# Single dots and single units of top-k: another order on VectorE in a transformer block with product-key experts

## The chip, the cores and the metric

The kernel runs on one core of a Trainium2 chip. Its time is device microseconds (us) of one launch; the number that counts is the median of the runs. Before the change it is 1940.72 us (three runs, 1938.71 to 1943.75).

## The reference

One transformer block over 256 tokens of width 2048: a norm, two attentions whose outputs are merged and projected, a residual, and then a layer of product-key experts ("peer"), to which the change belongs:

```python
q  = (xt @ w_query).reshape(T, 8, 256)                      # 8 heads
s1 = einsum('thd,hkd->thk', q[..., :128], sub_keys_1)        # 128 keys on either side
s2 = einsum('thd,hkd->thk', q[..., 128:], sub_keys_2)
v1, i1 = top_k(s1, 16);  v2, i2 = top_k(s2, 16)              # "lists"
cand = v1[..., :, None] + v2[..., None, :]                   # "sums"
top_s, pos = top_k(cand, 16)
eidx = i1*128 + i2 at pos                                    # "end": expert numbers
g = softmax(top_s)                                           # "weights"
# for every token, over 8 x 16 experts:
u = expert_down[ei];  a = gelu(einsum('cd,ced->ce', xi, u))  # "dots"
out = einsum('ce,ced->cd', a * g, expert_up[ei])
```

A final norm follows. All is float32; a row of expert_down or expert_up has 2048 numbers (8 KB).

## The kernel before

Every engine has a program written out by hand, and semaphores tie them together: an engine takes its instructions in the written order, so that one that waits holds up all behind it. PE is TensorE, ACT ScalarE, DVE VectorE; POOL issues the indirect gathers and SP the plain loads.

**Ahead of the experts.** Attention, merge and projections run as 31 blocks of weights in four pieces each. ACT makes the high part of a piece (`hi_piece`, L1524) and DVE the rest (`lo_piece`, L2007). The last four blocks (QRY0 = 27 to NBLK-1 = 30) make the queries, two heads in a block; `evac` copies a block's result out of PSUM, and PE's `key_scores` then gives the scores of these two heads.

**Tokens, slots, pairs.** The 256 tokens are two halves of 128, one token in a partition. Each half has 8 x 16 = 128 slots (head, rank). A pair k is two heads: k = 0 to 3 in half 0, 4 to 7 in half 1. DVE makes the top-k of a pair in four steps: `top_lists` (L2268 to L2278, once for each head), `top_sums` (L2296 and the same searching lines), `topk_end` (L2310 to L2352; eidx, the row numbers that POOL waits for; for the last pair also key_q, L2359) and, after ACT's exponential (`soft_pairs`, L1756), `topk_weights` (L2368 to L2372).

**Dots.** POOL gathers for slot t the 128 rows of expert_down that the tokens need (L1423, 1.0486 MB), t = 0 to 191. Most slots have their dot on DVE (`dot`, L2391) out of a ring of eight buffers (`down_rows`), in the order of t. For 38 slots of half 0 (PE_SLOTS, every third from 9 to 120) the rows go to a ring of four buffers (`pe_rows`) instead: PE transposes them (`turn`, L1109) and multiplies (`products`, L705, xT and rT), and DVE reads the diagonal seven slots later (`diag_dot`, L2417). The products of one such slot wait for the diagonal two such slots before, and the gather into a `pe_rows` buffer waits for the turn of the slot that had it. At slot 45 PE makes the scores of half 1 (`key_scores_1`), which wait until the four pairs' lists of half 0 are read.

**Top-k between the dots.** Dots go in groups of eight. `between(G)` puts top-k steps behind a group: TOPK_PARTS says which (0: both lists of a pair, 1: sums, 2: end). The ends of pairs 1 to 7 stand behind slots 15, 31, 47, 71, 87, 103 and 135.

**Behind slot 127.** `weights_0` on DVE (gelu and softmax, L2468 to L2479) gives half 0's weights; PE transposes them, and ACT starts a chain of 40 blocks (L1812 to L1830) that spreads them over expert numbers. PE makes eight x sets beside that chain (`x_sets`, from its block 8), and DVE copies them (`x_sets_out`, L2398) behind slots 138, 140 to 152; the dots from slot 160 need the first four. When the buffers of the last gathers are free, SP starts the loads of expert_up (`u_raw`, L688), which the last stage multiplies up to the end.

Of the kernel before, what the change touches and what calls it, by code (L numbers as in the profile page):

```python
# [25 lines left out]
ALU = mybir.AluOpType  # L26
ACT = mybir.ActivationFunctionType
AX_X = mybir.AxisListType.X
# [98 lines left out]
GS = 8  # L127
# [17 lines left out]
WARM = 2  # L145
SCORES_1_AT = 45
NUM0_AT = 57
TOPK_PARTS = {(1, 1): 0, (1, 2): 1}
TOPK_PARTS.update({(2 + j // 3, j % 3): 2 + j * 14 // 18 for j in range(18)})
TOPK_PARTS[7, 2] = 16  # L150
SOFT_LAST_AT = 4
LATE_AT = (42, 50, 58, 66, 74, 82)
LATE_FREE = (0, 0, 0, 0, 16, 32)
# [22 lines left out]
def build(nc, x, norm_mix_gain, w_in, nsa_gate_bias, fox_forget_bias, merge_gate_bias, k_cmp_pos, k_cmp_w1,  # L176
          k_cmp_w2, v_cmp_pos, v_cmp_w1, v_cmp_w2, w_up_nsa, w_up_fox, w_out, norm_ffn_gain, peer_w_query,
          peer_sub_keys_1, peer_sub_keys_2, peer_expert_down, peer_expert_up, norm_final_gain, consts, out):
    with ExitStack() as ctx:
# [31 lines left out]
        def const(name, parts=P):  # L211
            lo, hi = CT[name]
            return ct[0:parts, lo:hi]
# [489 lines left out]
        def _(pe):  # L703
# [408 lines left out]
            def products(n_, q):  # L1112

                r = round_of(n_, q)
                pe.wait_ge(rT_done, r + 1)
                if q == 0 and n_ >= 2:
                    pe.wait_ge(diag_done, n_ - 1)
                for k in range(4):
                    last = mm(psum[:, 2 + n_ % 2, 0:P], rT[:, r % ROUNDS, k, :], xT[:, 4 * q + k, :],
                              start=q == 0 and k == 0, stop=q == 3 and k == 3)  # L1120
                last.then_inc(rT_used, 1)
                if q == 3:
                    pe.wait_ge(rT_used, 4 * n_ + 4)
                    pe.sem_inc(dot_ps, 1)
# [360 lines left out]
        def _(act):  # L1485
# [364 lines left out]
            soft_pairs([0])  # L1850
            for r in range(4):
                row_out(r)
            soft_at = {k: TOPK_PARTS[k, 2] for k in range(1, 8)}
            for n_, t in enumerate(PE_SLOTS):
                for k in [k for k in soft_at if GS * soft_at[k] + GS <= t]:
                    soft_pairs([k])
                    del soft_at[k]
                if t == NUM0_AT:
                    lists_out()
                if t == X0_AT:  # L1860
                    for q in range(4):
                        x_groups_out(q)
                for q in range(4):
                    row_out(round_of(n_, q), 4 * n_ + q)
# [80 lines left out]
        def _(dve):  # L1945
# [4 lines left out]
            def seq(ins):  # L1950
                ins.then_inc(dve_seq, 1)
                n[0] += 1

            def settle():

                dve.wait_ge(dve_seq, n[0])
# [47 lines left out]
            def lo_piece(b, p):  # L2004

                dve.wait_ge(hi_done, b * 4 + (p + 1))
                tt(w_lo[:, p % 2], raw[:, p], f32(w_hi[:, p % 2]), ALU.subtract).then_inc(lo_done, 1)  # L2007
# [272 lines left out]
            def top_lists(half, h):  # L2280

                def scores(j):
                    return psum[:, SCORE_BANKS[half][j // 4], (j % 4) * NKEYS:(j % 4 + 1) * NKEYS]
                top16([(scores(2 * h + l), list2[:, 2 * (h % 2) + l, :], val[:, half, h, l, :], ind[:, half, h, l, :])
                       for l in range(2)])
                settle()
                if h % 2 == 1 and (half == 0 or h == PEER_H - 1):
                    V.sem_inc(topk_read, 1)
# [111 lines left out]
            def dot(t):  # L2400

                d, half, slot = ring_at(t), t // SLOTS, t % SLOTS
                dve.wait_ge(down_in[down_slot[d]], 16 * down_turn[d])
                if t == SLOTS:
                    dve.wait_ge(rT_done, X0_ROUND + 4)
                if t == SLOTS + QSLOTS:
                    dve.wait_ge(x_out, 4)
                row_dot(down_rows[down_slot[d]], xn[:, 0, :] if half == 0 else x_b[slot // QSLOTS][:],
                        dots[:, half, slot:slot + 1]).then_inc(down_used, 1)
# [10 lines left out]
            lo_x(KC, None, 2)  # L2420
            lo_x(KC, None, 3)
            lo_piece(QRY0, 2)
            V.tensor_copy(iota16, const("iota").unsqueeze(2).to_broadcast([P, TOPK, 2 * TOPK]))
            lo_piece(QRY0, 3)

# [25 lines left out]
            dot(4)  # L2451
            evac(NBLK - 2)
            lo_piece(NBLK - 1, 1)
            dve.wait_ge(ks_ps, 3)
            top_lists(0, 2)
            lo_piece(NBLK - 1, 2)
            dot(5)
            top_lists(0, 3)
            lo_piece(NBLK - 1, 3)
            dot(6)  # L2460
            dot(7)
            evac(NBLK - 1)
            topk_weights(1, 0, 0, 2)


            def gelu_inner(a, g1, g2):

# [153 lines left out]
                dve.wait_ge(x2_done, 1)  # L2621
                ts(xn[:, 1, OUT_COLS[1]], xres[:, 1, OUT_COLS[1]], rstd[:, i:i + 1], None, ALU.mult).then_inc(y_done, 1)

            def between(G):

                for (k, part), at_ in TOPK_PARTS.items():
                    if at_ + 2 == G and part == 2 and k < 7:
                        topk_weights(k + 1, k // 4, 2 * (k % 4), 2 * (k % 4) + 2)
                for (k, part), at_ in TOPK_PARTS.items():
                    if at_ != G:  # L2630
                        continue
                    half, h = k // 4, 2 * (k % 4)
                    if part == 0:
                        dve.wait_ge(ks_ps, 5 if half == 0 else 6)
                        top_lists(half, h)
                        top_lists(half, h + 1)
                    elif part == 1:
                        top_sums(half, h, h + 2)
                    else:
                        topk_end(half, h, h + 2)  # L2640

            V.tensor_copy(ident_r[:], ident)
            fours = ident.rearrange("p (g t) -> p g t", g=4)
            seq(V.tensor_reduce(quad[:], fours, AX_X, ALU.add))
            seq(tt(sel[:], fours[:, 0], fours[:, 1], ALU.add))
            for g in (2, 3):
                settle()
                seq(tt(sel[:], sel[:], fours[:, g], ALU.add))
            settle()
            V.tensor_copy(sel_r[:], sel[:])  # L2650
            ts(iota_neg[:], iota128[:], -1.0, None, ALU.mult).then_inc(tables_done, 1)
            for G in range(NG):
                for q in range(8 if G == 0 else 0, GS):
                    if G == SPREAD_G and q == 2:
                        dve.wait_ge(numT_done, 1)
                        dve.wait_ge(wT_done, 1)
                    t = GS * G + q
                    if t not in PE_SLOTS:
                        dot(t)
                    if t - DIAG_BEHIND in PE_SLOTS:  # L2660
                        diag_dot(PE_SLOTS.index(t - DIAG_BEHIND))
                    if t in range(X1_DOT, X1_DOT + 16, 2):
                        x_sets_out((t - X1_DOT) // 2)
                    if t == SLOTS + QSLOTS:
                        quad_inner(0)
                    if t == SLOTS + QSLOTS + GS:
                        quad_outer(0)
                between(G)
                if G == SLOTS // GS - 1:
                    weights_0()  # L2670
                if G == NG - 4:
                    topk_weights(8, 1, 6, 8)
# [59 lines left out]
```

## Time and profile before

| | us |
|---|---|
| median of three runs | 1940.72 |
| the profiled execution, its own time | 1938.48 |
| its span, from the first to the last instruction | 1936.7 |
| PE / DVE / ACT / POOL busy | 1811.2 / 1480.8 / 858.4 / 557.5 |
| dots by DVE in half 0 (L2391, xn), 91 of them | 205.9 |
| mean rate of all transfers over the span | 320 GB/s |

Busy shares are averages over stages. In the page's 40 slices (48.4 us each) the transfers run at 410 to 428 GB/s in nearly all from 823 us on, and DVE is at 8 or 9 tenths there; before, PE is the full one. The chain of work that ended last is told by the page as PE 52%, DMA 18%, DVE 18%; by line most of it is L705 (50%), gathers of expert_down (10% and 2%), dots (8%) and loads of expert_up (6%).

### The profile page before, as it was taken

What the parts mean: (1) busy time and instruction counts of PE and PEld (TensorE: products, weight loads), DVE (VectorE), ACT (ScalarE), POOL (GpSimd) and SP (SyncE); (2) the same over time, 40 slices, a digit from 0 to 9 for tenths busy, and PEclk for the clock granted to TensorE, in tenths of its full rate; (3) what the DMA queues carried; (4) which work ended last, traced back from release to release, by engine and by line L of the source; (5) the groups of instructions that cost most, each with busy time, mean ns of one, the idle gap of its engine ahead of it and who ended that gap; (6) DMA issues with size and microseconds to landing.
All of it is one profiled execution on the core that took longest, in us unless ns stands there. A gap on an engine that the chain in (4) does not pass through costs nothing.

```text
span 1936.7 us, 26533 instructions
## 1 busy us (share of the span) xinstructions
PE 1811.2 (94%) x10535; PEld 1497.9 (77%) x10535; DVE 1480.8 (76%) x2071; ACT 858.4 (44%) x1262; POOL 557.5 (29%) x369
## 2 busy tenths in 40 slices
PE   8999999999999989989998877679999999999997
PEld 7979987888899879978887744467677776677665
DVE  5454447544456557899999999999899989899888
ACT  4343336444443453332333399854344433444344
POOL 1302300000000001356566668742332114222211
PEclk9999999999999999999999999989999999999999
DMA  7864550365556746899999999999999999999996
GB/s 263 290 232 153 174 174 23 109 196 184 185 193 218 241 152 232 326 410 426 413 425 426 426 413 415 398 365 416 426 427 427 428 428 427 427 427 427 427 426 235
DMA packets 144725, 620.26 MB, mean 320 GB/s; under 512 B 9680, under 2 KB 24288, under 8 KB 86512
## 3 DMA queue, kind: packets, MB, share of 16 engines
q0 software_dynamic: 46352, 336.11, 41.8%
q1 hardware_dynamic: 95760, 280.05, 38.9%
q10 hardware_dynamic: 2512, 2.75, 0.4%
q8 instruction: 64, 1.05, 0.2%
q14 instruction: 37, 0.30, 0.0%
HBM read 616.77 MB, written 2.10 MB: 320 GB/s over the span
## 4 chain that ended last, share of the span: by engine, by line
PE 52%; DMA 18%; DVE 18%; issue 7%; ACT 3%; POOL 2%; DVEq 0%; ACTq 0%; POOLq 0%
PE psum L705 50%; DMA late_rows<-in_peer_expert_down_dram,eidx 10%; DVE down_rows L2391 8%; DMA u_raw<-in_peer_expert_up_dram 6%; DVE late_sum L2549 2%; DMA down_rows<-in_peer_expert_down_dram,eidx 2%; POOL down_rows L1423 2%; DVE u_lo L2528 1%; PE psum L1109 1%; POOL pe_rows L1423 0%; PE psum L723 0%; ACT oh L1822 0%; ACT w_hi L1524 0%; DVE c_b L2558 0%; ACT u_hi L1876 0%
## 5 line engine op out<-in xcount | busy, mean ns | idle before, releaser
L2007 DVE TENSOR_TENSOR w_lo<-raw,w_hi 128x2048 fp32r<-128x2048 f32 x124 | 286.1, 2307 | 329.2 <-ACT w_hi L1524 329.0
L1423 POOL DMA_INDIRECT down_rows<-in_peer_expert_down_dram,eidx x155 | 273.4, 1764 | 619.8 <-DVE eidx L2352 516.8
L1524 ACT CAST w_hi<-raw 128x2048 fp32r<-128x2048 f32 x124 | 236.8, 1910 | 394.4 <-PE psum L705 391.0
L705 PE MATMUL psum<-act_both,w_hi 128*128 128x256 f32 (+1 forms) x1664 | 387.1, 318 | 0.0
L1876 ACT CAST u_hi<-u_raw 128x2048 fp32r<-128x2048 f32 x112 | 214.3, 1914 | 357.7 <-DMA u_raw<-in_peer_expert_up_dram 352.3
L705 PE MATMUL psum<-act_both,w_lo 128*128 128x256 f32 x1088 | 305.0, 280 | 0.0
L705 PEld LDWEIGHTS psum<-act_both,w_hi 128*128 128x128 f32 x1664 | 276.0, 191 | 23.3 <-issue 0.6
L2528 DVE TENSOR_TENSOR u_lo<-u_raw,u_hi 128x2048 fp32r<-128x2048 f32 x112 | 258.2, 2305 | 0.0
L2391 DVE CUSTOM_DVE_ANT_0 down_rows<-down_rows,xn 128x2048 f32<-128x2048 f32 x91 | 205.9, 2288 | 8.7 <-DMA down_rows<-in_peer_expert_down_dram,eidx 8.1
L705 PEld LDWEIGHTS psum<-act_both,w_lo 128*128 128x128 f32 x1088 | 206.9, 190 | 0.0
L705 PE MATMUL psum<-w_hi,act_both 128*128 128x512 f32 x640 | 201.8, 393 | 0.2 <-DVE w_lo L2007 0.2
L705 PE MATMUL psum<-u_hi,c_hi 128*128 128x512 f32 x448 | 185.2, 413 | 10.7 <-DVE c_b L2558 7.8
L705 PE MATMUL psum<-xT,rT 128*128 128x128 f32 x1216 | 164.1, 284 | 21.2 <-DVE dots L2417 13.1
L705 PE MATMUL psum<-u_hi,c_lo 128*128 128x512 f32 x448 | 175.6, 392 | 0.0
L705 PEld LDWEIGHTS psum<-xT,rT 128*128 128x128 f32 x1216 | 150.3, 196 | 30.1 <-ACT rT L1843 17.7
L1843 ACT COPY rT<-psum 128x512 f32<-128x512 f32 x152 | 86.3, 588 | 187.1 <-PE psum L1109 180.5
L1423 POOL DMA_INDIRECT late_rows<-in_peer_expert_up_dram,eidx x64 | 90.3, 1411 | 246.0 <-DVE late_sum L2549 210.0
L2391 DVE CUSTOM_DVE_ANT_0 late_rows<-late_rows,xn 128x2048 f32<-128x2048 f32 x63 | 144.1, 2289 | 17.3 <-DMA late_rows<-in_peer_expert_down_dram,eidx 16.2
L2549 DVE SCALAR_TENSOR_TENSOR late_sum<-late_rows,gw,late_sum 128x2048 f32<-128x2048 f32 x62 | 145.4, 2345 | 2.0 <-DMA late_rows<-in_peer_expert_up_dram,eidx 0.8
L2391 DVE CUSTOM_DVE_ANT_0 down_rows<-down_rows,x_b 128x2048 f32<-128x2048 f32 x64 | 143.3, 2287 | 2.5 <-DMA down_rows<-in_peer_expert_down_dram,eidx 1.7
L1423 POOL DMA_INDIRECT late_rows<-in_peer_expert_down_dram,eidx x63 | 77.8, 1234 | 219.8 <-DVE keep L2391 184.8
L705 PEld LDWEIGHTS psum<-w_hi,act_both 128*128 128x128 f32 x640 | 121.0, 189 | 25.9 <-DVE w_lo L2007 0.6
(352 smaller groups left out, 3032.7 us busy)
## 6 DMA issues: line engine op xcount, KB each, us to landing
u_raw<-in_peer_expert_up_dram SPq DMA_DIRECT2D x128, 1024.0 KB
raw<-in_w_in_dram SPq DMA_DIRECT2D x76, 1024.0 KB, 5.0
raw<-in_w_out_dram SPq DMA_DIRECT2D x16, 1024.0 KB, 4.9
raw<-in_peer_w_query_dram SPq DMA_DIRECT2D x16, 1024.0 KB, 5.1
raw<-in_w_up_nsa_dram SPq DMA_DIRECT2D x8, 1024.0 KB, 5.1
raw<-in_w_up_fox_dram SPq DMA_DIRECT2D x8, 1024.0 KB, 5.0
cmp_w<-in_k_cmp_w_dram SPq DMA_DIRECT2D x4, 1024.0 KB, 10.6
cmp_w<-in_v_cmp_w_dram SPq DMA_DIRECT2D x4, 1024.0 KB, 10.7
```

The lines of the kernel that those rows point to most:

```text
L705: return nc.tensor.matmul(*a, skip_group_check=True, **k)
L1109: ins = nc.tensor.transpose(psum[:, r % 2, k * P:(k + 1) * P], src[:, (k0 + k) * P:(k0 + k + 1) * P], ident)
L1423: nc.gpsimd.indirect_dma_start(rows[:], None, table, bass.IndirectOffsetOnAxis(ap=eidx[:, half, slot:slot + 1], axis=0)).then_inc(landed, 16)
L1524: nc.scalar.copy(w_hi[:, p % 2], raw[:, p]).then_inc(hi_done, 1)
L1843: nc.scalar.copy(dst.rearrange("p k t -> p (k t)"), psum[:, r % 2, :]).then_inc(rT_done, 1)
L1876: nc.scalar.copy(u_hi[:, m % 2, :], u_raw[i % 4][:]).then_inc(u_hi_done, 1)
L2007: tt(w_lo[:, p % 2], raw[:, p], f32(w_hi[:, p % 2]), ALU.subtract).then_inc(lo_done, 1)
L2391: return V.tensor_tensor_reduce(out=rows[:], in0=rows[:], in1=x_, scale=1.0, scalar=0.0, op0=ALU.mult, op1=ALU.add, accum_out=out)
L2528: tt(u_lo[i % 4][:], u_raw[i % 4][:], f32(u_hi[:, m % 2, :]), ALU.subtract).then_inc(u_lo_done, 1)
L2549: ins = stt(late_sum[:], late_rows[r][:], w, late_sum[:], ALU.mult, ALU.add)
```

## The change

Nothing that is computed changes; the instructions of DVE stand in another order, and a few on PE and ACT follow it.

- In the last query block the dots 5 to 8 stand ahead of the first list of pair 1 (`top_lists(0, 2)`); its second list goes behind dot 10, its sums behind 11, its end behind 14, and the softmax weights of pair 0 behind slot 16.
- The small tables (`ident_r`, `quad`, `sel`, `sel_r`, `iota_neg`) go from ahead of the loop to the first query block, behind `lo_piece(QRY0, 2)`.
- Each of the 24 units of pairs 2 to 7 (first list, second list, sums, end) has a slot of its own, 4 or 5 apart: 19, 23, 28, 32 for pair 2, and so on to 111, 115, 120, 124 for pair 7. The weights of a pair follow 16 slots behind the end of the next one.
- Two waits follow: the second PE slot's products wait for the lists of pair 1, and ACT's exponentials stand ahead of the first PE slot behind the pair's end.

```diff
-TOPK_PARTS = {(1, 1): 0, (1, 2): 1}
-TOPK_PARTS.update({(2 + j // 3, j % 3): 2 + j * 14 // 18 for j in range(18)})
-TOPK_PARTS[7, 2] = 16
+TOPK_AT = {(1, LISTS, 1): 10, (1, SUMS): 11, (1, END): 14}
+TOPK_AT.update({u: 19 + 23 * j // 5 for j, u in enumerate(
+    (k, *part) for k in range(2, 8) for part in ((LISTS, 0), (LISTS, 1), (SUMS,), (END,)))})
+FIRST_DOTS = 9
...
+                if q == 0 and n_ == 1:
+                    pe.wait_ge(topk_read, 2)
...
-            soft_at = {k: TOPK_PARTS[k, 2] for k in range(1, 8)}
+            soft_at = {k: TOPK_AT[k, END] for k in range(1, 8)}
...
-                for k in [k for k in soft_at if GS * soft_at[k] + GS <= t]:
+                for k in [k for k in soft_at if soft_at[k] < t]:
...
             lo_piece(NBLK - 1, 1)
+            dot(5)
+            lo_piece(NBLK - 1, 2)
+            dot(6)
+            dot(7)
+            lo_piece(NBLK - 1, 3)
+            dot(8)
             dve.wait_ge(ks_ps, 3)
             top_lists(0, 2)
-            lo_piece(NBLK - 1, 2)
-            dot(5)
-            top_lists(0, 3)
-            lo_piece(NBLK - 1, 3)
-            dot(6)
-            dot(7)
             evac(NBLK - 1)
-            topk_weights(1, 0, 0, 2)
...
+            def behind_dot(t):
+
+                if t == 2 * GS:
+                    topk_weights(1, 0, 0, 2)
+                for (k, *part), at_ in TOPK_AT.items():
+                    half, h = k // 4, 2 * (k % 4)
+                    if part[0] == END and at_ + 2 * GS == t and k < 7:
+                        topk_weights(k + 1, half, h, h + 2)
+                    if at_ != t:
+                        continue
+                    if part[0] == LISTS:
+                        dve.wait_ge(ks_ps, k + 2 if half == 0 else 6)
+                        top_lists(half, h + part[1])
+                    elif part[0] == SUMS:
+                        top_sums(half, h, h + 2)
+                    else:
+                        topk_end(half, h, h + 2)
...
-                between(G)
+                    behind_dot(t)
                 if G == SLOTS // GS - 1:
                     weights_0()
```

The first place is DVE's program at the end of the last query block. `down_rows_110`, `_111` and `_112` hold the dots 6, 8 and 5, `_102` dot 7, `_103` dot 10; MAX and MAX_INDEX on psum are a list. Before:

```order
433 L2007 TENSOR_TENSOR w_lo<-raw,w_hi 128x2048
434 L2391 ISA down_rows_112,dots<-down_rows_112,xn 128x2048
...
436 L2268 MAX val<-psum 128x8 x2
...
443 L2007 TENSOR_TENSOR w_lo<-raw,w_hi 128x2048
444 L2391 ISA down_rows_110,dots<-down_rows_110,xn 128x2048
...
446 L2391 ISA down_rows_102,dots<-down_rows_102,xn 128x2048
...
448 L2036 COPY qT<-psum 128x512
449 L2368 TENSOR_REDUCE small<-gw_122 128x2
...
452 L2642 CAST ident_r<-ct 128x128
```

And with the change, from dot 5 to dot 11:

```order
432 L2395 ISA down_rows_112,dots<-down_rows_112,xn 128x2048
...
434 L2011 TENSOR_TENSOR w_lo<-raw,w_hi 128x2048
435 L2395 ISA down_rows_110,dots<-down_rows_110,xn 128x2048
...
437 L2395 ISA down_rows_102,dots<-down_rows_102,xn 128x2048
...
439 L2011 TENSOR_TENSOR w_lo<-raw,w_hi 128x2048
440 L2395 ISA down_rows_111,dots<-down_rows_111,xn 128x2048
...
442 L2272 MAX val<-psum 128x8 x2
...
449 L2040 COPY qT<-psum 128x512
450 L2395 ISA down_rows_103,dots<-down_rows_103,xn 128x2048
...
452 L2272 MAX val<-psum 128x8 x2
...
459 L2395 ISA down_rows_106,dots<-down_rows_106,xn 128x2048
```

A list, the weights and the tables left the stretch ahead of the copy qT and right behind it, and dot 8 came in ahead of it; the second list stands between dots 10 and 11.

The second place is DVE's program at slot 127 and `weights_0` (whose first instruction is the one on pabf from dots). `gw_123<-top` is the first instruction of pair 7's end, and dots with `x_b_150` are those of half 1. Before:

```order
965 L2391 ISA down_rows_105,dots<-down_rows_105,xn 128x2048
...
967 L2417 ISA diag,dots<-psum,ct 128x128
...
969 L2391 ISA down_rows_107,dots<-down_rows_107,xn 128x2048
...
973 L2391 ISA down_rows_102,dots<-down_rows_102,xn 128x2048
...
977 L2468 TENSOR_TENSOR pabf<-dots 128x128
...
982 L2391 ISA down_rows_103,dots<-down_rows_103,x_b_150 128x2048
...
996 L2391 ISA down_rows_102,dots<-down_rows_102,x_b_150 128x2048
...
998 L2310 TENSOR_TENSOR gw_123<-top 128x32
...
1017 L2359 TENSOR_TENSOR key_q_137<-key_176,quad 128x128 x2
```

And with the change:

```order
965 L2395 ISA down_rows_105,dots<-down_rows_105,xn 128x2048
...
967 L2421 ISA diag,dots<-psum,ct 128x128
...
969 L2314 TENSOR_TENSOR gw_123<-top 128x32
...
988 L2363 TENSOR_TENSOR key_q_137<-key_176,quad 128x128 x2
...
990 L2395 ISA down_rows_107,dots<-down_rows_107,xn 128x2048
...
994 L2395 ISA down_rows_102,dots<-down_rows_102,xn 128x2048
...
998 L2480 TENSOR_TENSOR pabf<-dots 128x128
...
1003 L2395 ISA down_rows_103,dots<-down_rows_103,x_b_150 128x2048
```

The whole end of pair 7 moved from behind eight dots of half 1 to three dots ahead of `weights_0`.

## Rows read from the trace of the kernel before

**Rows 1.** Windows: PE, PEld, DVE, ACT, POOL busy, granted clock, DMA share, GB/s.

```profile
850.00:860.00 10.00, 9.46 (x79) 8.73 (x77) 9.83 (x27) 3.16 (x7) 8.61 (x5) 1.00 0.96 353
...
940.00:950.00 10.00, 9.61 (x84) 9.21 (x83) 9.77 (x14) 3.72 (x7) 6.51 (x4) 1.00 0.97 388
950.00:960.00 10.00, 9.22 (x77) 8.43 (x76) 9.03 (x30) 3.42 (x6) 7.16 (x6) 1.00 1.01 397
960.00:1110.00 150.00, 135.08 (x1087) 126.35 (x1086) 140.80 (x343) 48.43 (x87) 96.97 (x63) 0.98 1.01 426
...
1330.00:1900.00 570.00, 559.48 (x2253) 401.27 (x2253) 521.28 (x483) 234.42 (x336) 146.27 (x114) 1.00 1.01 425
```

**Rows 2.** Timeline of PE and of POOL in the dots of half 0.

```profile
845.29 1.61 PE L705 MATMUL psum<-xT,rT 128*128 128x128 f32 x8 [4.47 <-DVE dots L2417]
...
915.27 1.82 PE L705 MATMUL psum<-keysT,qT 128*32 128x128 f32 x51
...
850.10 2.70 POOL L1423 DMA_INDIRECT pe_rows<-in_peer_expert_down_dram,eidx  x1 [7.83 <-PE psum L1109]
...
942.30 1.49 POOL L1423 DMA_INDIRECT pe_rows<-in_peer_expert_down_dram,eidx  x1 [5.49 <-PE psum L1109]
```

**Rows 3.** Waits of PE, 840 to 915 us: us in total, times, longest.

```profile
PE psum L705 <- DVE dots L2417: 7.5, 3, 4.5
```

**Rows 4.** Timeline of DVE: slot 103, slot 127, the end of pair 7, x set 0.

```profile
1049.55 2.29 DVE L2391 CUSTOM_DVE_ANT_0 down_rows<-down_rows,xn 128x2048 f32<-128x2048 f32 x1 [1.40 <-DMA down_rows<-in_peer_expert_down_dram,eidx]
...
1109.73 2.29 DVE L2391 CUSTOM_DVE_ANT_0 down_rows<-down_rows,xn 128x2048 f32<-128x2048 f32 x1
...
1131.83 0.19 DVE L2310 TENSOR_TENSOR gw<-top 128x32 f32<-128x32 f32 x1
...
1137.75 2.29 DVE L2391 CUSTOM_DVE_ANT_0 down_rows<-down_rows,x_b 128x2048 f32<-128x2048 f32 x1
...
1146.64 0.69 DVE L2398 COPY x_b<-psum 128x512 f32<-128x512 f32 x1 [2.18 <-PE psum L705]
```

**Rows 5.** Timeline of SP: the first load of expert_up behind the gathers.

```profile
1274.17 2.18 SPq L688 DMA_DIRECT2D u_raw<-in_peer_expert_up_dram  x4
```

**Rows 6.** Timeline of DVE, 807 to 845 us: start, length, line, operation, [idle before].

```profile
807.56 0.49 DVE L2268 MAX8 val<-psum 128x8 f32<-128x128 f32 x2
...
810.57 2.29 DVE L2007 TENSOR_TENSOR w_lo<-raw,w_hi 128x2048 fp32r<-128x2048 f32 x1
...
819.24 0.69 DVE L2036 COPY qT<-psum 128x512 f32<-128x512 f32 x1 [1.96 <-PE psum L705]
821.40 0.19 DVE L2368 TENSOR_REDUCE small<-gw 128x2 f32<-128x32 f32 x1 [1.47 <-ACT gw L1756]
...
822.05 0.23 DVE L2642 CAST ident_r<-ct 128x128 fp32r<-128x128 f32 x1
...
823.28 0.45 DVE L2296 TENSOR_TENSOR cand<-val 128x128 f32<-128x128 f32 x2
...
826.48 2.29 DVE L2391 CUSTOM_DVE_ANT_0 down_rows<-down_rows,xn 128x2048 f32<-128x2048 f32 x1
...
837.55 0.19 DVE L2310 TENSOR_TENSOR gw<-top 128x32 f32<-128x32 f32 x1
...
842.64 2.29 DVE L2391 CUSTOM_DVE_ANT_0 down_rows<-down_rows,xn 128x2048 f32<-128x2048 f32 x1
...
844.85 0.29 DVE L2417 CUSTOM_DVE_ANT_0 diag<-psum,ct 128x128 f32<-128x128 f32 x1
```

**Rows 7.** Timeline of POOL: gathers issued beside a list, and beside a dot.

```profile
807.96 0.94 POOL L1423 DMA_INDIRECT down_rows<-in_peer_expert_down_dram,eidx  x1 [7.15 <-PE psum L705]
...
829.05 2.75 POOL L1423 DMA_INDIRECT pe_rows<-in_peer_expert_down_dram,eidx  x1 [4.67 <-DVE dots L2391]
```

**Rows 8.** Timeline of DVE in the first query block.

```profile
738.09 2.29 DVE L2007 TENSOR_TENSOR w_lo<-raw,w_hi 128x2048 fp32r<-128x2048 f32 x1 [3.17 <-ACT w_hi L1524]
```

**Rows 9.** Waits of DVE, 819 to 1112 us, the largest sum.

```profile
DVE down_rows L2391 <- DMA down_rows<-in_peer_expert_down_dram,eidx: 5.8, 3, 2.6
```

More of the change, by code:

```diff
@@ L147 @@
 NUM0_AT = 57
-TOPK_PARTS = {(1, 1): 0, (1, 2): 1}
-TOPK_PARTS.update({(2 + j // 3, j % 3): 2 + j * 14 // 18 for j in range(18)})
-TOPK_PARTS[7, 2] = 16
+LISTS, SUMS, END = "lists", "sums", "end"
+TOPK_AT = {(1, LISTS, 1): 10, (1, SUMS): 11, (1, END): 14}
+TOPK_AT.update({u: 19 + 23 * j // 5 for j, u in enumerate(
+    (k, *part) for k in range(2, 8) for part in ((LISTS, 0), (LISTS, 1), (SUMS,), (END,)))})
+FIRST_DOTS = 9
 SOFT_LAST_AT = 4
@@ L2422, in _ @@
             lo_piece(QRY0, 2)
+            V.tensor_copy(ident_r[:], ident)
+            fours = ident.rearrange("p (g t) -> p g t", g=4)
+            seq(V.tensor_reduce(quad[:], fours, AX_X, ALU.add))
+            seq(tt(sel[:], fours[:, 0], fours[:, 1], ALU.add))
+            for g in (2, 3):
+                settle()
+                seq(tt(sel[:], sel[:], fours[:, g], ALU.add))
+            settle()
+            V.tensor_copy(sel_r[:], sel[:])
+            ts(iota_neg[:], iota128[:], -1.0, None, ALU.mult).then_inc(tables_done, 1)
             V.tensor_copy(iota16, const("iota").unsqueeze(2).to_broadcast([P, TOPK, 2 * TOPK]))
@@ L2622, in final_1 @@
                 ts(xn[:, 1, OUT_COLS[1]], xres[:, 1, OUT_COLS[1]], rstd[:, i:i + 1], None, ALU.mult).then_inc(y_done, 1)
[L2624 to L2630, printed above, removed]
-                        continue
[L2632 to L2637, printed above, removed]
+            def behind_dot(t):
[6 more added lines that the diff above has]
+                    if at_ != t:
+                        continue
+                    if part[0] == LISTS:
+                        dve.wait_ge(ks_ps, k + 2 if half == 0 else 6)
+                        top_lists(half, h + part[1])
+                    elif part[0] == SUMS:
                         top_sums(half, h, h + 2)
@@ L2640, in between @@
                         topk_end(half, h, h + 2)
[L2642 to L2651, printed above, removed]
             for G in range(NG):
-                for q in range(8 if G == 0 else 0, GS):
+                for q in range(GS):
                     if G == SPREAD_G and q == 2:
@@ L2657, in _ @@
                     t = GS * G + q
+                    if t < FIRST_DOTS:
+                        continue
                     if t not in PE_SLOTS:
```

## The prediction, on record before the changed kernel ran

> **What bounds the kernel now.** I read the slices of the page first (transfers at 410 to 428 GB/s in nearly all from 823 us on), then windows by stage, then the waits of DVE, PE and POOL inside the dots of half 0, then the timelines at both ends of that stage. In the windows [rows 1] the last stage moves 425 GB/s from 1330 to 1900 us, and the gathers of 960 to 1110 us run at 426. A gather of 1.0486 MB takes 1.0486/0.426 = 2.46 us, and while every buffer is refilled in time the dots of half 0 can't end before the last of their gathers has landed. The moment at which a gather lands at this pace I call the front.
>
> The front is held up in two places [rows 1]: 353 instead of 426 GB/s in 850 to 860 us (10 x 73/426 = 1.7 us lost), 388 and 397 in 940 to 960 us (0.9 + 0.7 = 1.6 us). Together 3.3 us. At both a gather into `pe_rows` had waited for PE's turn, 7.83 and 5.49 us [rows 2], and PE was late because its products waited for DVE's diagonals: 7.5 us in three waits before slot 45 [rows 3], the longest 4.47 us [rows 2].
>
> At the stage's end DVE stands on the front: slot 103's dot waits for its rows and starts at 1049.55; 24 gathers on, the front is at 1049.55 + 24 x 2.456 = 1108.5, and slot 127's dot starts at 1109.73, 1.2 us behind it [rows 4]. Behind that, `weights_0` starts ACT's chain, and DVE waits at x set 0 (2.18 us at 1146.64), which comes out of that chain [rows 4]. From there to the first load of expert_up at 1274.17 [rows 5] it is DVE's dots that release the buffers, and the last stage is transfers at full rate. So the end moves with the start of `weights_0`. I call its shift w: earlier if the gathers land sooner, later if DVE falls further behind them.
>
> **What the change costs, step by step.** One row of each kind gives the durations: a dot 844.85 - 842.64 = 2.21 us, a list 810.57 - 807.56 = 3.0, sums 826.48 - 823.28 = 3.2, an end 842.64 - 837.55 = 5.1, weights 822.05 - 821.40 = 0.65, tables 823.28 - 822.05 = 1.2 [rows 6]; the last end, with key_q, 1137.75 - 1131.83 = 5.9 [rows 4].
>
> *Last query block.* A list (3.0) leaves, a dot (2.2) comes. The copy qT waits 1.96 us for PE [rows 6], so DVE has room, and PE sets when it ends, at 819.93. Nothing in the sum. What can cost is the gathers' issue. POOL issues one in 0.94 us beside a list and in 2.75 beside a dot [rows 7], and at 807.96, where the stream starts, a dot will now run instead of the list: the stream may start up to 1.8 us later. Bounds 0 and 1.8; I take 0, because the fourth of these gathers waits for the last `lo_piece` anyway, which now runs about 0.8 us sooner. The upper end is rival C.
> The Trainium skill, "SBUF — State Buffer", section "Who interferes with whom", says that while VectorE runs an operation that takes the port it shares with GpSimd, GpSimd can't write the descriptors of its DMAs. The trace agrees as far as 0.94 against 2.75 us goes; by the rule in full the sum would be 1.8 us larger.
>
> *Tables.* 1.2 us go to where DVE waits 3.17 us for ACT [rows 8]: hidden, at worst 1.2 us on the first query block if that cover were gone.
>
> *From 819.93 to the first diagonal.* Before: 844.85 - 819.93 = 24.9 us. Now dots 10 and 11 (4.4), a list (3.0), sums (3.2), dots 13 and 14 (4.4), an end (5.1), dot 16 (2.2): 22.3. The diagonal comes 2.6 us sooner, and PE's wait of 4.47 shrinks by as much. Up to slot 25 DVE now does the weights and one list each behind 19 and 23 (6.65 us), where before both lists and the sums stood behind 23 (9.2): it is 2.6 + 2.55 = 5.1 us ahead of its old place. PE, 2.6 sooner itself, loses its second wait (1.5). By slot 40 the lead is about 4.9 (sums 3.2, weights 0.65, an end 5.1 and a list 3.0, against weights, an end and two lists), so of the third wait some 0.7 stays. PE reaches the scores of half 1 at 915.27 [rows 2] about 4.9 us sooner. Both late gathers then start 2.6 and 4.9 us sooner, more than the 1.7 and 1.6 us that their dips lost. I take both dips as filled: the front gains 3.3 us. Bounds: 0 (another buffer comes late in their place) and 3.3 (no more is lost there).
>
> *Single units between the dots.* Three slots cost DVE two dots and a diagonal of 0.2, 4.63 us, and the front 7.37, so DVE makes up 2.74 us in three slots, 0.91 in one. An end of 5.1 behind slot 106 is down to 0.5 at 111; the first list there makes it 3.5, which is gone by 115; the second list there is gone by 119. DVE is on the front at slot 119.
>
> *Pair 7's end.* From the start of dot 119 to that of dot 127 DVE now does 7 dots (119, 121 to 126; 15.5), the sums (3.2), two diagonals (0.4), weights (0.65) and the end (5.9): 25.7 us. The front moves 8 x 2.456 = 19.6 us. Dot 127 starts 6.1 us behind the front; before 1.2. This costs 4.9 us ahead of `weights_0`. Bounds: 2.7 (if dot 119 started a whole dot ahead of what I take) and 5.9 (the whole end).
>
> *Behind `weights_0`.* The 5.9 us that left the dots of half 1 are not won: the first dots of half 1 end sooner, but x set 0 comes from the chain, 34 us behind the start of `weights_0` either way (1146.64 less 1112.2, which is dot 127's start, 2.2 and a diagonal), and DVE's wait of 2.18 there [rows 4] becomes about 8.1. From x set 0 on everything stands as before.
>
> *Waits added.* The second PE slot's products wait for the list behind dot 10, done near 825 us (819.93 + 2.2 + 3.0), while PE's first turns of that ring come later: nothing. ACT's exponentials stand ahead of the first PE slot behind an end; behind them on ACT wait that slot's copies, but its products wait for a diagonal that DVE does behind the same end anyway, so nothing is lost.
>
> The sum: w = +4.9 - 3.3 = +1.6 us. The profiled execution takes 1938.48 us and would take 1940.1; it lies 2.24 us under the median, so against the runs shown I forecast 1940.72 + 1.6 = **1942.3 us**.
>
> **Rivals.**
>
> A, slower: the dips stay or multiply. Its place is the `pe_rows` ring: a gather waits for the turn of the slot that had its buffer, PE for a diagonal, and DVE now has a unit behind every fourth or fifth slot, each of which can stand ahead of a diagonal. For it: three such waits in 75 us [rows 3]. Against: the lead of 2.6 to 5 us, and no dip at all in 150 us that hold the same units [rows 1]. Price: with the two old dips in place the 4.9 us of pair 7's end stand alone, 1945.6; every further dip adds 1.7. It decides from the third dip on: above 1946.5.
>
> B, faster: DVE takes what it needs out of its waits. Between 819.93 and `weights_0` it waited 1.47 us for ACT [rows 6] and 5.8 for gathers [rows 9], about 7.3. Its work there changes by + 3.0 (list) + 5.9 (end) - 1.2 (tables) - 2.2 (dot 8) = +5.5. If these waits all went, w = 5.5 - 7.3 = -1.8: 1938.9; with pair 7's end wholly hidden and the front's gain kept, w = -3.3: 1937.4. For it: the waits stand in the table. Against: waits for gathers end with the front, and the added work comes last, where nothing can be made up in advance.
>
> C, the stream of gathers starts 1.8 us late at 808 us, because its first issue falls beside a dot [rows 7]: the front gains 1.5 instead of 3.3, w = 3.4, 1944.1. For it: the two rows. Against: the fourth gather's own wait covers part of it.
>
> D, the query block: the rows of dots 6 to 8 have not landed, the last `lo_piece` stands behind them, and PE's block ends later by what is left of a dot, some 2.2 us on top of the forecast: 1944.5. Against: DVE itself waits 1.96 us for PE there.
>
> **How the numbers follow.** Chances: forecast 0.52, A 0.2, B 0.15, C 0.08, D 0.05. What a measurement of this kernel can tell from no change is about 0.3%, 5.8 us: faster is below 1934.9, slower above 1946.5. B ends at 1937.4 by its own price; half of its share is left for a gain beyond that: 0.08. Of A about half lies at three dips or more: 0.1. The rest, 0.82, is no change. The range takes in B and A up to its third dip, with 1.4 us on the low side for the spread of the runs: 1936.0 to 1946.5.
>
> **What would show it.** In the profile of the changed kernel: the copy qT of the last query block still ends near 819.9 us; PE's waits for diagonals before slot 45 sum to about 2.6 instead of 7.5 us; windows 850 to 860 and 940 to 960 us stand at 420 GB/s or more; slot 127's dot starts near 1111.3 although its rows landed some 6 us before, with pair 7's end three dots ahead of it; the wait at x set 0 is near 8 us; the first load of expert_up comes near 1275.8. The prediction is wrong if the dips stay (A), if slot 127's dot starts before 1108 (B), or if the wait at x set 0 does not grow: then the 5.9 us are won behind it, and the time falls to about 1936.

## The result

The changed kernel is slower by about a quarter of a per cent: 1945.51 us median (1942.92 to 1950.64, 20 runs) against 1940.61 us (20 runs) for the one before, ratio 1.0028, 95% interval 1.0021 to 1.0034. That is +4.9 us, where +1.6 was forecast. The time is inside the range, 1.0 us under its end.

The profiled execution took 1944.61 us (1938.48 before). The windows of the two dips, as in [rows 1]:

```profile
850.00:860.00 10.00, 9.37 (x80) 8.84 (x79) 9.86 (x26) 3.64 (x7) 6.72 (x5) 1.00 1.02 429
...
940.00:950.00 10.00, 8.93 (x76) 8.36 (x74) 9.36 (x27) 2.92 (x8) 8.47 (x5) 1.00 1.00 396
950.00:960.00 10.00, 9.38 (x80) 8.74 (x78) 8.22 (x21) 3.74 (x7) 6.52 (x4) 1.00 1.00 410
```

The first dip is gone (429 against 353 GB/s). Most of the second is still there: 10 x 30/426 + 10 x 16/426 = 1.1 us lost, where it was 1.6 before.

VectorE at the end of half 0 and behind it, as in [rows 4]: slot 119's dot, the end of pair 7, the dots 125 and 127, the start of `weights_0`, x set 0.

```profile
1088.02 2.29 DVE L2395 CUSTOM_DVE_ANT_0 down_rows<-down_rows,xn 128x2048 f32<-128x2048 f32 x1
...
1103.36 0.18 DVE L2314 TENSOR_TENSOR gw<-top 128x32 f32<-128x32 f32 x1
...
1109.27 2.29 DVE L2395 CUSTOM_DVE_ANT_0 down_rows<-down_rows,xn 128x2048 f32<-128x2048 f32 x1
...
1113.69 2.29 DVE L2395 CUSTOM_DVE_ANT_0 down_rows<-down_rows,xn 128x2048 f32<-128x2048 f32 x1
...
1116.30 0.29 DVE L2480 TENSOR_TENSOR pabf<-dots 128x128 f32<-128x128 f32 x1
...
1150.59 0.69 DVE L2402 COPY x_b<-psum 128x512 f32<-128x512 f32 x1 [8.08 <-PE psum L707]
```

In the kernel before, `weights_0` started here:

```profile
1112.35 0.29 DVE L2468 TENSOR_TENSOR pabf<-dots 128x128 f32<-128x128 f32 x1
```

From slot 119's dot to slot 127's it is 1113.69 - 1088.02 = 25.67 us, of which the end takes 5.91. Dot 127 starts 3.96 us later than in [rows 4], `weights_0` and x set 0 come 3.95 later, and the wait at x set 0 has grown from 2.18 to 8.08 us. The first load of expert_up, as in [rows 5], is 4.05 us later:

```profile
1278.22 2.44 SPq L690 DMA_DIRECT2D u_raw<-in_peer_expert_up_dram  x4
```

So some 4 us of the loss are there when `weights_0` starts. From this load to the end it is 664.2 us, before 662.5; in the twelve profiles of this study it is 662.2 to 665.4 in no order with the edits. One reading of it in the changed kernel's profile is the window 1600 to 1700 us, with a granted clock of 0.97 where the kernel before has 1.00. I don't count this difference as the change's.

### The profile page after: what moved, and what is told of

It reads as the page before. It is cut to its first block, busy times and chain, and to the rows that moved or that the text cites. A ratio compares the mean times of both kernels' runs of the same rounds, so it can differ in the third digit from the quotient of the medians.

```text
span 1942.4 us, 26550 instructions
## 1 busy us (share of the span) xinstructions
PE 1810.3 (93%) x10535; PEld 1499.5 (77%) x10535; DVE 1481.2 (76%) x2071; ACT 857.3 (44%) x1262; POOL 577.9 (30%) x369
## 4 chain that ended last, share of the span: by engine, by line
PE 65%; DVE 13%; DMA 13%; issue 4%; ACT 3%; POOL 1%; DVEq 0%; ACTq 0%
PE psum L707 62%; DVE down_rows L2395 7%; DMA u_raw<-in_peer_expert_up_dram 6%; DMA late_rows<-in_peer_expert_down_dram,eidx 6%; PE psum L1111 2%; DMA down_rows<-in_peer_expert_down_dram,eidx 2%; POOL down_rows L1427 1%; DVE u_lo L2540 1%; ACT rT L1847 1%; PE psum L725 0%; ACT oh L1826 0%; ACT w_hi L1528 0%; DVE late_sum L2561 0%; DVE w_lo L2011 0%; ACT u_hi L1880 0%
## 5 line engine op out<-in xcount | busy, mean ns | idle before, releaser
L1427 POOL DMA_INDIRECT down_rows<-in_peer_expert_down_dram,eidx x155 | 282.0, 1819 | 622.9 <-DVE eidx L2356 516.9
L707 PEld LDWEIGHTS psum<-xT,rT 128*128 128x128 f32 x1216 | 150.3, 196 | 22.4 <-ACT rT L1847 14.9
L1427 POOL DMA_INDIRECT late_rows<-in_peer_expert_up_dram,eidx x64 | 94.4, 1476 | 243.8 <-DVE late_sum L2561 206.2
L1427 POOL DMA_INDIRECT late_rows<-in_peer_expert_down_dram,eidx x63 | 86.9, 1380 | 210.4 <-DVE keep L2395 174.7
```

The lines of the kernel that those rows point to most:

```text
L707: return nc.tensor.matmul(*a, skip_group_check=True, **k)
L1427: nc.gpsimd.indirect_dma_start(rows[:], None, table, bass.IndirectOffsetOnAxis(ap=eidx[:, half, slot:slot + 1], axis=0)).then_inc(landed, 16)
```

## Reading the profiles on one scale

Executions differ by up to 5 us in the stages ahead of the experts (807.5 to 812.4 us at the point named next). All numbers in this table therefore count from the first gather that waits for PE near 808 us ([rows 7], at 807.96 there). "Landed" is the end of the last packet of slot 127's gather, worked out by counting the packets that the trace holds (128 to a gather; an estimate, since the count does not tell a late packet of this gather from an early one of the next); "lag" is from there to the start of its dot. A gather reports its end by sixteen semaphore updates, and "reported" is the last of the sixteen that the trace has for slot 127.

| kernel | landed | reported | dot 127 | lag | `weights_0` | wait at x set 0 | first load | ratio to before, 95% |
|---|---|---|---|---|---|---|---|---|
| before | 298.8 | 301.6 | 301.8 | 3.0 | 304.4 | 2.2 | 466.2 | |
| changed | 297.5 | 299.6 | 305.7 | 8.2 | 308.3 | 8.1 | 470.3 | 1.0028 (1.0021 to 1.0034) |
| e1 | 297.6 | 300.7 | 300.9 | 3.3 | 303.5 | 1.9 | 465.5 | 0.9990 (0.9981 to 0.9999) |
| e2 | 299.0 | 300.9 | 301.6 | 2.6 | 310.0 | 8.0 | 471.6 | 1.0018 (1.0009 to 1.0027) |
| e3 | 296.5 | 298.4 | 298.7 | 2.2 | 301.3 | 1.9 | 463.4 | 0.9988 (0.9979 to 0.9997) |
| e4 | 296.8 | 299.9 | 300.1 | 3.3 | 302.7 | 2.1 | 464.9 | 1.0001 (0.9990 to 1.0013) |
| e5 | 295.1 | 298.7 | 298.9 | 3.8 | 301.5 | 2.2 | 463.5 | 0.9994 (0.9985 to 1.0004) |
| e6 | 298.3 | 300.5 | 301.1 | 2.8 | 303.7 | 1.8 | 465.4 | 1.0014 (1.0004 to 1.0023) |
| e6 again | 297.7 | 300.3 | 300.8 | 3.1 | 303.4 | 2.0 | 465.0 | 1.0003 (0.9993 to 1.0013) |
| e7 | 296.7 | 299.5 | 303.0 | 6.3 | 305.6 | 8.1 | 467.3 | 1.0022 (1.0010 to 1.0034) |
| e8 | 296.7 | 299.1 | 299.1 | 2.4 | 301.7 | 6.7 | 463.7 | 0.9984 (0.9975 to 0.9993) |
| e9 | 296.2 | 298.2 | 298.5 | 2.3 | 301.2 | 6.9 | 463.0 | 0.9984 (0.9975 to 0.9993) |

Where a dot near slot 127 waits for its rows (dot 118 in the changed kernel, e1 and e5, dot 127 in e8), it starts 0.02 us behind the last update. So the dots go by "reported", which comes 1.9 to 3.6 us behind "landed"; a lag of 2 to 4 us is mostly this and not arrears of DVE. Where the pair's end does not stand close ahead, dot 127 starts 0.0 to 0.7 us behind "reported"; in the changed kernel it is 6.1, in e7 3.4.

In every row the first load follows `weights_0` by 161.6 to 162.1 us, whether x set 0 was waited for 2 or 8 us. That is the prediction's rule, that the end moves with `weights_0`, over all the edits. The medians follow the first load to within 2 us, except in the first twelve runs of e6 and in e7, whose medians stand 3 to 4 us above what their profiles show; differences of that size are read from this table and not from the ratios.

## The experiments

**e1: the end of pair 7 back behind slot 135, all else as changed.**

```diff
+TOPK_AT[7, END] = 135
```

> The changed kernel with only pair 7's end back behind slot 135 (as in the kernel before). Theory (the end ahead of weights_0 is the loss): slot 127's dot stood 8.2 us behind the landing of its rows, of which 5.9 us is this end; without it the lag is the smallest that a dot has, about 2.3, and weights_0 starts at about 1116.3 - 5.9 = 1110.4 us, 2 us sooner than in the kernel before (1112.35), since the rows land 1.3 us sooner and the lag is 0.7 smaller. Time about 1938.6 us, 2 below the kernel before. x set 0 waits about 2.2 us again. Rival 1 (the single units between the dots are the loss): weights_0 stays near 1116, time near 1945. Rival 2 (the later start of the gathers in the query block is the loss): the same, near 1945.

Measured 1937.98 us, ratio 0.9990. Dot 127, `weights_0` and x set 0:

```profile
1109.05 2.28 DVE L2396 CUSTOM_DVE_ANT_0 down_rows<-down_rows,xn 128x2048 f32<-128x2048 f32 x1
...
1111.66 0.29 DVE L2481 TENSOR_TENSOR pabf<-dots 128x128 f32<-128x128 f32 x1
...
1145.62 0.69 DVE L2403 COPY x_b<-psum 128x512 f32<-128x512 f32 x1 [1.85 <-PE psum L708]
```

One moved unit turns the loss into a small gain. The rows land as in the changed kernel (297.6), the lag falls from 8.2 to 3.3 us: both rivals fall, since single units and the query block are all still there. `weights_0` is 1.3 us later than expected: the rows, though landed at the same time, are reported 1.1 us later than in the changed kernel (300.7 against 299.6), and dot 127 starts 0.2 behind that. The median falls by more than `weights_0` (about 7.4 us from the changed kernel, by the two ratios, against 4.8), within the scatter of the medians.

**e2: the kernel before, with only the end of pair 7 ahead of `weights_0`.**

```diff
-TOPK_PARTS[7, 2] = 16
+TOPK_PARTS[7, 2] = 15
```

> The kernel before with only pair 7's end moved from behind slot 135 to behind slot 127, ahead of weights_0. Theory: weights_0 starts 5.9 us later, 1118.2 us; x set 0 waits 2.2 + 5.9 = 8.1 us, as in the changed kernel; nothing of the 5.9 us comes back, time about 1946.5 us. Rivals 1 and 2: the end is hidden or comes back behind x set 0, time within 1.5 us of 1940.6.

Measured 1943.90 us, ratio 1.0018 (+3.5 us, 1.7 to 5.2). Dot 127, the end, `weights_0`, x set 0:

```profile
1114.09 2.29 DVE L2391 CUSTOM_DVE_ANT_0 down_rows<-down_rows,xn 128x2048 f32<-128x2048 f32 x1
...
1116.51 0.19 DVE L2310 TENSOR_TENSOR gw<-top 128x32 f32<-128x32 f32 x1
...
1122.44 0.28 DVE L2468 TENSOR_TENSOR pabf<-dots 128x128 f32<-128x128 f32 x1
...
1156.64 0.69 DVE L2398 COPY x_b<-psum 128x512 f32<-128x512 f32 x1 [8.00 <-PE psum L705]
```

The end alone makes the loss: `weights_0` is 5.6 us later (310.0 against 304.4), the first load 5.4, and x set 0 shows the same 8 us of wait. The median says 3.5 us, and 5.4 lies just beyond its interval; from what, these runs don't tell.

**e3: e1, with a list beside the gathers at 808 us.**

```diff
             dot(6)
-            dot(7)
-            lo_piece(NBLK - 1, 3)
-            dot(8)
             dve.wait_ge(ks_ps, 3)
             top_lists(0, 2)
+            lo_piece(NBLK - 1, 3)
+            dot(7)
+            dot(8)
```

> As e1_end7_back, and in the last query block the first list of pair 1 stands behind dot 6 and ahead of the last lo_piece (dots 7 and 8 behind that), so that a list and not a dot runs beside the gathers issued from 808 us on. Theory: these three gathers are issued in about 0.94 us each instead of 2.62, 1.94 and 1.89, their rows land 1 to 1.9 us sooner, as in the kernel before, and all that follows moves by about 1.1 us: weights_0 at about 1109.3 us, time about 1937.5. Rival (the issue's time does not matter, the stream is held by the buffers): no shift against e1, weights_0 within 0.3 us of it.

Measured 1938.38 us, ratio 0.9988. POOL in the changed kernel, where a dot and then `lo_piece` run beside these three gathers:

```profile
807.95 2.62 POOL L1427 DMA_INDIRECT down_rows<-in_peer_expert_down_dram,eidx  x1 [5.34 <-PE psum L707]
810.88 1.94 POOL L1427 DMA_INDIRECT down_rows<-in_peer_expert_down_dram,eidx  x1 [0.30 <-issue]
813.12 1.89 POOL L1427 DMA_INDIRECT down_rows<-in_peer_expert_down_dram,eidx  x1 [0.30 <-issue]
```

and in e3, with the list beside the first two and `lo_piece` beside the third:

```profile
809.15 0.94 POOL L1428 DMA_INDIRECT down_rows<-in_peer_expert_down_dram,eidx  x1 [5.34 <-PE psum L708]
810.40 0.94 POOL L1428 DMA_INDIRECT down_rows<-in_peer_expert_down_dram,eidx  x1 [0.30 <-issue]
811.64 3.05 POOL L1428 DMA_INDIRECT down_rows<-in_peer_expert_down_dram,eidx  x1 [0.30 <-issue]
```

From slot 16 to slot 127 the rows land 1.1 to 1.4 us sooner than in e1, `weights_0` starts 2.2 sooner (the rest of it because the reports come closer behind the landing, 1.9 us against 3.1). So the stream's start is held by the issue of the first gathers, and this was rival C of the prediction. The median did not resolve it against e1.

**e4: e1, with the x groups of PE (32 multiplications with xn, 3.7 us in one piece) ahead of slot 69 instead of 51.**

```diff
-X0_AT = 51
+X0_AT = 69
```

> As e1_end7_back, and PE makes the x groups ahead of slot 69 instead of slot 51, so that they no longer stand six slots behind the scores of half 1. Theory (the second dip comes from two pieces of other PE work, 5.9 and 3.7 us, too close for PE to recover 0.6 us a PE slot): gathers land without a step above 2.75 us between slots 60 and 66, the windows 940 to 960 us stand at 420 GB/s or more, and all later rows land about 1.1 us sooner than in e1_end7_back; time about 1937. Rival (the dip comes from DVE's diagonals): the dip stays and nothing moves.

Measured 1940.87 us, ratio 1.0001. The windows of the second dip in e1:

```profile
940.00:950.00 10.00, 8.90 (x75) 8.33 (x75) 9.25 (x27) 3.19 (x7) 8.46 (x5) 1.00 0.99 391
950.00:960.00 10.00, 9.37 (x80) 8.74 (x79) 8.22 (x19) 3.90 (x7) 6.79 (x5) 1.00 1.01 414
```

and in e4:

```profile
940.00:950.00 10.00, 9.38 (x79) 8.98 (x80) 9.86 (x27) 3.90 (x9) 7.91 (x5) 1.00 1.01 424
950.00:960.00 10.00, 9.46 (x79) 8.76 (x78) 9.54 (x27) 3.02 (x6) 8.35 (x6) 1.00 1.01 425
```

The dip is gone, with DVE's order as it was and with PE at the scores of half 1 only 0.3 us sooner than in the kernel before (107.0 us behind the first gather, against 107.3). So the dip needs two pieces of PE's other work (scores of half 1 and x groups) that stand close together, and it isn't made by diagonals alone. The rows land 0.8 us sooner, `weights_0` starts 0.8 sooner than in e1; the median doesn't show it.

**e5: e3 and e4 together.**

> e3_list_at_808 and e4_x0_later together (pair 7's end behind slot 135, the first list of pair 1 beside the gathers at 808 us, the x groups ahead of slot 69). Theory: the gains add: from the first gather of the stream, slot 127's rows land 3 to 3.5 us sooner than in the kernel before (298.7 us), weights_0 starts about 300.5 us behind it (304.4 before), time about 1936.5. Rival (DVE, not the gathers, then sets slot 127): the rows land sooner but weights_0 moves by less than 2 us against the kernel before.

Measured 1939.50 us, ratio 0.9994. The rows land 3.7 us sooner than in the kernel before, a little more than expected, but `weights_0` (301.5) is no sooner than in e3 (301.3): the lag is 3.8 us. The theory's 300.5 missed by 1 us, and the rival's "less than 2 us" did not come either (2.8 won). Against e3 the landing won 1.3 and the report nothing (298.7 against 298.4); the dot starts 0.2 us behind the report in both. So DVE's own work, the rival's reason, is not shown to set slot 127: dot 118 still waits 0.56 us for its rows, whose report comes 3.8 us behind their landing, and from there DVE goes at the pace of the gathers. Why the report lags more in some profiles than in others these runs don't tell.

**e6, twice: e1, with the units of pairs 2 to 7 in the old groups.**

```diff
+TOPK_PARTS = {}
+TOPK_PARTS.update({(2 + j // 3, j % 3): GS * (2 + j * 14 // 18) + GS - 1 for j in range(18)})
+for (k_, part_), t_ in TOPK_PARTS.items():
+    TOPK_AT.update({(k_, LISTS, 0): t_, (k_, LISTS, 1): t_} if part_ == 0 else {(k_, (None, SUMS, END)[part_]): t_})
+TOPK_AT[7, END] = 135
```

> As e1_end7_back, but the units of pairs 2 to 7 stand in groups behind the slots at which they stood in the kernel before (both lists together, often with the sums); only the query block, pair 1 and the tables are as changed. Theory: the first dip stays filled (its diagonal still comes 2.3 us sooner), so the rows land about 0.7 us sooner than in the kernel before from 860 us on, the second dip stays as before, the lag at slot 127 is 3.0 as before: weights_0 about 1111.6, time about 1939.9, 1.3 above e1. Rival 1 (single units are a loss): faster than e1, by 1 us or more.

> e6_groups once more, because its runs spread from 1938.55 to 1946.74 us, wider than those of the others, while its profile shows weights_0 303.7 us behind the first gather of the stream, 0.7 sooner than in the kernel before. Theory (single units are worth about 1 us by way of the second dip): time 1939 to 1940, and the profile as before. Rival (groups cost more than single units in most executions): time near 1943 again, and a profile whose gathers show further steps.

Measured 1943.17 us (1.0014), then 1940.93 (1.0003). The profiles agree with each other: rows landed at 298.3 and 297.7, `weights_0` at 303.7 and 303.4, nothing later than in e1 by more than 0.7 us. So spreading the units is worth under 1 us at `weights_0`. The median of the first twelve runs stands 3 to 4 us above what their own profile shows, and I can't say from what.

**e7: as changed, the units 22/5 slots apart; pair 7's end behind slot 120.**

```diff
-TOPK_AT.update({u: 19 + 23 * j // 5 for j, u in enumerate(
+TOPK_AT.update({u: 19 + 22 * j // 5 for j, u in enumerate(
```

> The changed kernel with the units of pairs 2 to 7 a little closer (22/5 slots apart instead of 23/5): pair 7's sums stand behind slot 115 and its end behind slot 120, still ahead of weights_0, seven slots before it instead of three. Theory (DVE makes up 0.91 us a slot, and only what it can't make up before slot 127 is lost): of the end's 5.9 us some 5.5 are made up by slot 127 (six dots and three diagonals take 13.9 us while seven gathers take 17.2, and the lag may end at its least), so weights_0 starts 3.5 to 5 us sooner than in the changed kernel measured from the first gather of the stream (308.35 us there), 303.5 to 305; x set 0 still waits about 8 us, which costs nothing. Time about 1938 to 1940, as e1_end7_back. Rival (any end ahead of weights_0 costs its whole length): weights_0 within 1 us of the changed kernel's, time about 1945.

Measured 1945.67 us, ratio 1.0022. Dot 119, the end, the dots 121 and 127:

```profile
1089.55 2.29 DVE L2395 CUSTOM_DVE_ANT_0 down_rows<-down_rows,xn 128x2048 f32<-128x2048 f32 x1
1091.77 0.19 DVE L2314 TENSOR_TENSOR gw<-top 128x32 f32<-128x32 f32 x1
...
1097.67 2.28 DVE L2395 CUSTOM_DVE_ANT_0 down_rows<-down_rows,xn 128x2048 f32<-128x2048 f32 x1
...
1111.37 2.29 DVE L2395 CUSTOM_DVE_ANT_0 down_rows<-down_rows,xn 128x2048 f32<-128x2048 f32 x1
```

A miss: `weights_0` starts 2.8 us sooner than in the changed kernel, where 3.5 to 5 were expected and the rival had less than 1. I had let DVE make up 0.9 us a slot up to 127. But the last PE slot is 120. From 121 on every slot is a dot: (1111.37 - 1097.67)/6 = 2.28 us a slot with its two diagonals, against 2.46 for a gather, 0.2 won a slot. Besides, the sums behind slot 115 had left dot 119 a lag of 4.3 us, 2 more than in the changed kernel, before the end began. The lag at slot 127 fell only to 6.3 us. The median is the rival's 1945, some 3 us above what this profile (the fastest of the ten runs) shows by its first load; that stays open.

**e8: the same with 21/5, the end behind slot 115.**

> The changed kernel with the units of pairs 2 to 7 closer still (21/5 slots apart): pair 7's end stands behind slot 115, ahead of weights_0 as before. e7_closer taught that DVE makes up little behind slot 120: no PE slot comes after it, so each slot has a dot of DVE and only some 0.2 us is won. Theory: of the end's 5.9 us the five slots 116 to 120 take back 4.5 and the seven behind them 1.4, so the lag at slot 127 is within 1 us of its least (dot 127 starts 2.3 to 3.5 us behind the landing, 8.2 in the changed kernel, 6.4 in e7_closer), weights_0 starts 301.5 to 303.5 us behind the first gather of the stream, 5 to 7 sooner than in the changed kernel; time about 1938. Rival (the closer units make DVE late for diagonals earlier on, and the gathers pay): new steps above 2.75 us among the gathers of slots 70 to 120, weights_0 above 305.

Measured 1937.30 us, ratio 0.9984. Dot 127, `weights_0`, x set 0:

```profile
1106.64 2.29 DVE L2395 CUSTOM_DVE_ANT_0 down_rows<-down_rows,xn 128x2048 f32<-128x2048 f32 x1 [0.17 <-DMA down_rows<-in_peer_expert_down_dram,eidx]
...
1109.26 0.29 DVE L2480 TENSOR_TENSOR pabf<-dots 128x128 f32<-128x128 f32 x1
...
1143.54 0.69 DVE L2402 COPY x_b<-psum 128x512 f32<-128x512 f32 x1 [6.66 <-PE psum L707]
```

Dot 127 waits for its rows again, the lag is down to 2.4, and `weights_0` starts at 301.7, 6.6 us sooner than in the changed kernel. The end still stands ahead of `weights_0`; it costs nothing that shows once the slots 116 to 120, two of them PE's, lie behind it too. No step above 2.62 us among the gathers of slots 70 to 120: the rival falls.

**e9: e8 with the list as in e3.**

> e8_closer_still with the first list of pair 1 beside the gathers at 808 us (as in e3_list_at_808). Theory: rows land 1.3 us sooner throughout, weights_0 about 1 us sooner than in e8_closer_still, time about 1937. Rival: DVE, not the gathers, sets slot 127 there, and weights_0 stays.

Measured 1936.61 us, the lowest median here, ratio 0.9984 (3.1 us faster than before, 1.4 to 4.9). Rows 0.5 us sooner than in e8 and `weights_0` 0.5 sooner; e8's own stream had started sooner than the other kernels with a dot at 808 us (slot 16 landed at 14.1 against 14.9 to 15.3; with the list 13.5 to 13.7), so the expected 1.3 were not to be had.

## Why the prediction came out as it did

The time lies in the range, but the change is 4.9 us where 1.6 was forecast: the loss was sized well, the gain was not.

**Right: that the end moves with `weights_0`, and that the end of pair 7 is the loss.** The lag at slot 127 grew by 8.2 - 3.0 = 5.2 us, forecast 4.9; from dot 119 to dot 127 it is 25.67 us, forecast 25.7. The 5.9 us taken from the dots of half 1 were not won: 8.08 us at x set 0, forecast 8.1. e1 and e2 show it from both sides. Counted from the report of slot 127's rows instead of their landing, dot 127 stood 0.2 us behind and now stands 6.1: then the loss is the whole end, the upper bound, and the gain is 2.0 us instead of the 1.3 below. Both splits leave the same 4 us, and the scatter of the reports does not let one profile of each decide between them.

**Mis-sized: the front's gain.** The term was 3.3 us; the rows of slot 127 land 298.8 - 297.5 = 1.3 us sooner. Two parts failed.

The first is "Bounds 0 and 1.8; I take 0" for the gathers' issue in the query block. It is 1.1: the first gather takes 2.62 us to issue instead of 0.94, slot 16 lands 1.1 us later, and the fourth gather's own wait did not cover it. With a list there instead (e3) the rows come 1.1 us sooner or more. This was rival C, held at 0.08, and it came true for two thirds of its price, inside the likeliest case.

The second is "I take both dips as filled". The first dip was filled; of the second, 1.1 us stayed (396 and 410 GB/s, where the prediction asked for 420). PE was to be 4.9 us sooner at the scores of half 1 and was 1.5 sooner (913.77 against 915.27 [rows 2]). PE's waits for diagonals did fall, from 7.5 us in three [rows 3] to

```profile
PE psum L707 <- DVE dots L2421: 2.1, 1, 2.1
```

but PE's way shows two new delays. Turns of the slots 12, 33 and 36 in the kernel before:

```profile
833.09 1.04 PE L1109 MATMUL psum<-ct,pe_rows 128*128 128x128 f32 x8
...
887.17 1.04 PE L1109 MATMUL psum<-ct,pe_rows 128*128 128x128 f32 x8
...
893.88 1.04 PE L1109 MATMUL psum<-ct,pe_rows 128*128 128x128 f32 x8
```

and in the changed one, with the products between the last two:

```profile
835.70 1.04 PE L1111 MATMUL psum<-ct,pe_rows 128*128 128x128 f32 x8
...
883.30 1.04 PE L1111 MATMUL psum<-ct,pe_rows 128*128 128x128 f32 x8
...
886.45 1.56 PE L707 MATMUL psum<-xT,rT 128*128 128x128 f32 x8 [2.11 <-DVE dots L2421]
887.80 1.06 PE L1111 MATMUL psum<-ct,pe_rows 128*128 128x128 f32 x4
...
893.48 1.04 PE L1111 MATMUL psum<-ct,pe_rows 128*128 128x128 f32 x8
...
913.77 4.32 PE L707 MATMUL psum<-keysT,qT 128*32 128x128 f32 x96
```

PE starts 2.6 us late at slot 12. Of this 1.5 us is slot 9, whose rows came later (its turn starts at 826.57 against 825.09), and 1.1 is TensorE's clock: behind its wait for those rows the granted clock was 0.55 on average in 825 to 830 us and 0.76 in 830 to 835, and 0.66 and 1.00 in the kernel before, where 1.00 is the upper level, 2.4 GHz, and 0.5 the lower, 1.2 GHz. This first delay did not cost the front: in e1, with the clock at 1.00 there, PE is at slot 12 as early as before (833.10), and the rows of slot 127 land at 297.6, as in the changed kernel.

PE is then 3.9 us ahead at slot 33, and has 0.4 left at slot 36. At slot 33 the products wait for slot 27's diagonal, which DVE reads behind dot 34, and pair 2's end now stands behind dot 32, right ahead of it. I had compared DVE's place at slots 25 and 40 and not between them. Slot 27's diagonal in the kernel before,

```profile
887.40 0.29 DVE L2417 CUSTOM_DVE_ANT_0 diag<-psum,ct 128x128 f32<-128x128 f32 x1
```

and in the changed one, only 1.4 us sooner, where I had 5:

```profile
886.01 0.28 DVE L2421 CUSTOM_DVE_ANT_0 diag<-psum,ct 128x128 f32<-128x128 f32 x1
```

The wait comes again at this slot in e1 (3.10 us) and e4 (2.84). Of the 3.5 us lost most of the rest is again the clock: behind the wait it was 0.70 in 885 to 890 us, 1.00 in the kernel before, and eight products take 1.56 us where 1.16 is usual. The sum of PE's waits is no measure by itself: in e1, the same program up to slot 124, it is 6.2 us in three, and the rows land no later. Rival A named such a place, a unit ahead of a diagonal; what stayed of the dips, 1.1 us, is a third of its price.

e4 adds what I had not seen: the second dip is not for diagonals to fill alone. Moving PE's x groups away removes it, with the wait at slot 33 still there.

**Right as worked out:** the tables cost nothing (DVE waits 1.95 us for ACT behind them, 3.17 before [rows 8]); the first diagonal comes 844.85 - 842.60 = 2.25 us sooner, forecast 2.6; dots 6 to 8 found their rows in the query block (rival D fell); no wait of ACT's exponentials shows. The copy qT of the last query block ends at 820.27 us, forecast near 819.9.

**Open.** Of the 4.9 us between the medians 4.0 are found at `weights_0`. Whether the rest is the change's or scatter isn't settled; the interval is 4.1 to 6.6 us. Nor is it known why the medians of e6's first twelve runs and of e7 stand 3 to 4 us above their profiles.

## What to carry to other kernels

Work put ahead of a milestone costs what the engine can't make up before that milestone, and the rate of making up is a property of the stretch: here 0.9 us a slot while every third slot's dot is PE's and 0.2 behind the last of these. Before moving a unit, ask what follows it up to the milestone, not how much idle time the stage has in all. When a wait of one engine for another is to vanish, follow the pair through every point between the two that you checked. And before an engine is called late for its data, look at when the data was reported to it, not at the end of the packets.

## What the runs showed that was not expected

A gather's issue on POOL took 0.94 us beside a list and 1.9 to 3.05 us beside a dot or a `lo_piece`, at the start of the stream. It holds for the whole stage: in 765 to 1110 us of the kernel before, 68 issues began with 0.94 us wholly beside such an instruction, and 66 of them took more than 1.1 us (median 2.1); of 45 beside none, 43 took less. Where the DMA queue had run dry this moved the later landings by 1.1 to 1.4 us (e3 against e1), and by 0.5 in e9 against e8. The last of a gather's sixteen updates came 1.9 to 3.6 us behind the landing of slot 127's rows, more in some profiles than in others. And 6 us of DVE work could stand before `weights_0` (e8) or behind it (e1, e3) at nearly the same time.
